# One 8 KB row per partition for the two-chunk weights of a 32-expert block on one Trainium2 core

**Profile.** The page is one execution under the profiler, slowest core; times in us unless marked ns, Lnnn a source line. Parts: engine busy times, 40 slices in busy tenths (PEclk is TensorE's granted clock), DMA queues, the critical chain, the costliest instruction groups (busy, mean ns, idle before and its releaser), DMA issues.

```text
span 1204.1 us, 14297 instructions
## 1 busy us (share of the span) xinstructions
PE 1077.0 (89%) x5340; PEld 475.6 (39%) x5340; DVE 356.3 (30%) x603; ACT 201.9 (17%) x309; POOL 47.2 (4%) x39
## 2 busy tenths in 40 slices
PE   7399888999999999999999999999999999999987
PEld 6299786333333333333333333333333333333333
DVE  5155763522222222222222222222222222222323
ACT  3133743111111111111111111111111111111124
POOL 1050170000000000000000000000000000000000
PEclk9699999899999999999999999999999999999989
DMA  6647559999999999999999999999999999999930
GB/s 221 177 168 280 193 195 382 385 373 417 417 418 418 418 417 418 417 418 418 418 418 418 418 418 418 418 417 418 418 418 418 418 417 418 418 417 417 407 135 35
DMA packets 82448, 440.83 MB, mean 366 GB/s; under 512 B 7192, under 2 KB 11064, under 8 KB 47224
## 3 DMA queue, kind: packets, MB, share of 16 engines
q1 hardware_dynamic: 82184, 440.45, 90.8%
q10 hardware_dynamic: 240, 0.05, 0.0%
HBM read 437.84 MB, written 2.62 MB: 366 GB/s over the span
## 4 chain that ended last, share of the span: by engine, by line
PE 35%; DMA 30%; SPq 28%; DVE 3%; issue 2%; ACT 1%; POOL 1%; DVEq 0%; ACTq 0%
PE ps L710 33%; DMA ring<-in_w_down 27%; SPq L311 16%; SPq L307 12%; DMA ring<-in_w_in 3%; POOL ring_split L480 1%; PE ps L967 1%; DVE mid_split L1199 1%; ACT ring_split L515 0%; DVE ring L1145 0%; PE ps L923 0%; PE ps L848 0%; PE ps L813 0%; DVE mid L1196 0%; SPq L386 0%
## 5 line engine op out<-in xcount | busy, mean ns | idle before, releaser
L710 PE MATMUL ps<-ring,xg 128*64 128x512 f32 x2048 | 447.8, 595 | 0.9 <-DVE xg L1287 0.9
L710 PE MATMUL ps<-ring,mid 128*64 128x512 f32 (+1 forms) x1088 | 272.6, 604 | 68.8 <-DMA ring<-in_w_down 67.4
L710 PEld LDWEIGHTS ps<-ring,xg 128*64 128x64 f32 x2048 | 144.4, 137 | 300.1 <-issue 299.0
L1287 DVE TENSOR_TENSOR xg<-ps,consts 128x512 f32<-128x512 f32 x32 | 22.1, 692 | 672.7 <-PE ps L923 672.7
L710 PEld LDWEIGHTS ps<-ring,mid 128*64 128x64 f32 (+1 forms) x1088 | 77.6, 140 | 241.2 <-DMA ring<-in_w_down 134.2
L622 ACT ACTIVATE gu_sb<-ps 128x1024 f32<-128x1024 f32 x32 | 32.8, 1024 | 448.7 <-PE ps L710 448.7
L710 PE MATMUL ps<-acc_split,ring_split 128*128 128x256 f32 x384 | 72.5, 290 | 21.0 <-DVE ring_split L1092 21.0
L1320 DVE TENSOR_TENSOR acc<-acc,ps 128x1024 f32<-128x1024 f32 x66 | 77.4, 1214 | 12.1 <-PE ps L710 12.1
L710 PEld LDWEIGHTS ps<-acc_split,ring_split 128*128 128x128 f32 x384 | 62.3, 199 | 21.3 <-DVE ring_split L1092 21.2
L632 ACT ACTIVATE y_sb<-ps 128x512 f32<-128x512 f32 x32 | 19.1, 598 | 289.9 <-PE ps L710 289.9
L710 PE MATMUL ps<-y_sb,sel 64*128 64x512 f32 x256 | 63.6, 615 | 0.7 <-ACT y_sb L632 0.7
(11 more groups left out here) (167 smaller groups left out, 628.7 us busy)
## 6 DMA issues: line engine op xcount, KB each, us to landing
ring<-in_w_gate_up SPq DMA_DIRECT2D x256, 1024.0 KB, 20.5
ring<-in_w_down SPq DMA_DIRECT2D x128, 1024.0 KB, 24.0
ring<-in_w_in SPq DMA_DIRECT2D x15, 1024.0 KB, 5.6
ring<-in_w_out SPq DMA_DIRECT2D x4, 1024.0 KB, 4.9
ring<-in_w_ple_gate SPq DMA_DIRECT2D x4, 1024.0 KB, 13.5
ring<-in_w_o_pool SPq DMA_DIRECT2D x2, 1024.0 KB, 7.5
ring<-in_w_o_attn SPq DMA_DIRECT2D x2, 1024.0 KB, 7.2
bias_rows<-xg SPq DMA_DIRECT2D x1, 1536.0 KB
```

What stands on the lines that cost most here:

```text
L710: return pe.matmul(o, l, r, start=start, stop=stop, **kw)
L1287: tt(xg[:, h, :, :].rearrange("p (a c) s -> p a c s", a=2), bank(6).rearrange("p (c a s) -> p a c s", c=4, a=2), consts[:, C_FFN:C_FFN + K ...
```

**Starting point.**

| what | value |
|---|---|
| time, median of 3 runs | 1205.16 us (1203.37 to 1205.65) |
| span of the profiled execution | 1204.1 us |
| TensorE matmul busy | 1077.0 us (89%) |
| VectorE / ScalarE / GpSimd busy | 356.3 / 201.9 / 47.2 us |
| moved by DMA | 440.83 MB, 366 GB/s over the span |
| DMA packets | 82,448, of which 47,224 under 8 KB |
| TensorE waiting for `w_down`, page's group of the down matmuls | 67.4 us |

**Task.**

```python
def run_block(args):                  # tokens of one expert
    tok, wt, e = args
    xb = hf[tok]
    gu = xb @ w_gate_up[e] + b_gate_up[e]          # 1024 x 2048: 8 MB
    glu_in = jnp.minimum(gu[:, 0::2], SWIGLU_LIMIT)
    lin = jnp.clip(gu[:, 1::2], -SWIGLU_LIMIT, SWIGLU_LIMIT)
    hid = (lin + 1) * (glu_in * jax.nn.sigmoid(SWIGLU_ALPHA * glu_in))
    y = hid @ w_down[e] + b_down[e]                # 1024 x 1024: 4 MB
    return y * wt[:, None]
...
x = x + merged @ w_out[i]             # merged: w_o_attn and w_o_pool, 2 MB each
...
x = x + jax.nn.sigmoid(hp @ w_ple_gate[i]) * (p[i] @ w_ple_proj[i])   # w_ple_gate: 4 MB
```

**Modification.** The host lays out `w_down`, `w_ple_gate`, `w_o_attn` and `w_o_pool` in units of 1 MB: for each unit and partition the two 4 KB rows that it receives stand side by side as one 8 KB row. The loads read such a unit as one row per partition. The destination bytes in SBUF, the order of the loads, the waits, the slots and all arithmetic are the same. The diff's other lines remove blank lines.

```diff
         def two_chunks(w, u):
-            return w[2 * u * P:(2 * u + 2) * P, :].rearrange("(j p) n -> p j n", p=P)
+            return w[u].rearrange("p (j n) -> p j n", j=2)
...
             def load_down(e, u, landed):
-                src = w_down[e] if isinstance(e, int) else w_down[bass.ds(e, 1)].rearrange("o d f -> (o d) f")
-                sp.dma_start(slot2(16 + u), two_chunks(src, u)).then_inc(landed, 16)
+                src = w_down[e, u] if isinstance(e, int) else w_down[bass.ds(e, 1), u].rearrange("o p n -> (o p) n")
+                sp.dma_start(ring[:, 16 + u, :], src).then_inc(landed, 16)
...
                     for u in range(4):
-                        src = w_down[bass.ds(e, 1)].rearrange("o d f -> (o d) f")
-                        sp.dma_start(slot2(u), two_chunks(src, u)).then_inc(s_dn_last[u], 16)
+                        src = w_down[bass.ds(e, 1), u].rearrange("o p n -> (o p) n")
+                        sp.dma_start(ring[:, u, :], src).then_inc(s_dn_last[u], 16)
...
+    def units(name, *lead):
+        n = inputs[name].shape[-1]
+        w = f(name, *lead, -1, 2, P, n)
+        return np.ascontiguousarray(np.swapaxes(w, -3, -2)).reshape(*lead, w.shape[len(lead)], P, 2 * n)
...
-        "w_o_attn": f("w_o_attn", AW, D), "w_o_pool": f("w_o_pool", AW, D), 
+        "w_o_attn": units("w_o_attn"), "w_o_pool": units("w_o_pool"),
...
-        "router_b": f("router_b", E), "w_gate_up": f("w_gate_up", E, D, NW), "w_down": f("w_down", E, D, D),
-        "b_down": f("b_down", E, D), "w_ple_gate": f("w_ple_gate", D, D), "w_ple_proj": f("w_ple_proj", PLE, D),
+        "router_b": f("router_b", E), "w_gate_up": f("w_gate_up", E, D, NW), "w_down": units("w_down", E),
+        "b_down": f("b_down", E, D), "w_ple_gate": units("w_ple_gate"), "w_ple_proj": f("w_ple_proj", PLE, D),
```

**Effect.** Faster: a run takes 0.74% less time than it did.

The changed kernel takes 1196.7 us (median of 4 runs, 1194.14 to 1198.01) against 1205.33 us (4 runs): ratio 0.9926, 95% interval 0.9911 to 0.994. That is 8.6 us less.

What follows compares the result with a forecast made beforehand. Weight transfer was taken to bound the kernel between about 380 and 1060 us, TensorE the stages at either end; 28 experts x 0.32 us = 9 us off 1205.2 gave 1196 us, range 1192 to 1201.

Steps and rivals of the forecast that it cites:

- The cause: In the weight stream, 4 KB rows move at 409 GB/s and 8 KB rows at 422: 0.32 us less per expert.
- The place where it counts: From 219 us to TensorE's last wait near 1060 us, an unbroken stream; all saving on the path, 3 us slack per expert.
- The sum: Over the stream from 219 to 1060 us: 28 experts x 0.32 us = 9 us, giving 1196 us.
- The other weights: Down loads after about 1060 us, w_ple_gate and the w_o weights add at most a few tenths.
- The rival: Down stretch's 409 GB/s comes from TensorE and queue, not packet size; time stays 1205 us; chance of within 0.2%: 0.09.

**Why the prediction held.**

**The cause.** It was forecast that 4 KB rows cost more per byte than 8 KB rows and that this sets the time. That is shown. With the new layout but the rows cut to 4 KB, the kernel took 1205.85 us against 1205.06 us before; with 8 KB rows set 32 KB apart it took 1197.64 us; with four 2 KB rows 1221.68 us. The number of rows decides, not their place in memory, as far as it was varied (the two rows of a partition 512 KB or 256 bytes apart, the rows of a load 32 KB apart or adjoining). A row has a fixed cost of about 9.4 ns on its DMA engine, from the expert's period at 8, 4 and 2 KB (29.82, 30.12 and 30.73 us).

The Trainium skill bears on this in "DMA: Bandwidth & Descriptors". Its section "Why small descriptors are slow (HBM only)" states a fixed overhead of about 3 cycles per packet on a bus inside the DMA engine, and beside it 32 bytes of descriptor metadata for each operation. If that bus runs at the 850 MHz that the page gives for the fabric, the 3 cycles are an estimate of 3.5 ns. The runs show 9.4 ns per row, and the measurement decides: by the 3 cycles alone the gain would have been near 3 us, an estimate, where 8.6 us were measured. In its section "iDMA fabric" the page lists 408.7 GB/s for one stream alone of 1 MiB loads with 4 KiB rows. The trace agrees: 409 GB/s in the stretch of 4 KB rows.

**The place where it counts.** It was forecast that the saving is on the path from the start of the long gate-up run to TensorE's last wait near 1060 us, as the DMA engines never idle there and TensorE has about 3 us to spare per expert. The end of that stretch was right: TensorE's last wait for a load ended at 1059.8 us before and at 1049.2 us after. The trace after has the same shape: DMA share 1.01, TensorE idle 2.6 us in 30. The start was not right. The stream that began at 219 us isn't unbroken: its loads wait for slots that TensorE frees, and in 242 to 243 us the DMA engines of the kernel before moved nothing (share 0.55 over 240 to 245 us). It is unbroken from about 246 us. The fill at the start and the end after 1060 us stay bound by TensorE. The time between the same two issues of SyncE, near 269 and near 1110 us, fell by 8.4 us.

**The sum.** It was 28 experts x 0.32 us = 9 us, 1196 us in all; 1196.7 us was measured. Both terms were slightly too high. The count is 27: (1059.8 - 246) / 30.12 us, and SyncE issued the down loads of 27 experts between 258 and 1037 us. The price per expert is 0.30 us by the period over 600 us. It had been taken from rates rounded to whole GB/s in stretches of 8 and 20 us; one GB/s at this rate is 0.024 us on 4.19 MB, enough for the miss. So the sum should have been 27 x 0.30 = 8.1 us, where the traced pair gives 8.4 us and the medians 8.6 us (interval 0.6% to 0.9% of 1205 us). The runs do not resolve the rest.

**The other weights.** Tenths at most were forecast for w_ple_gate, the w_o weights and the down loads after 1060 us. With w_down alone in the new layout the kernel took 1197.62 us, and with only the other three in 8 KB rows 1205.85 us: no effect beyond the spread of the runs, which is wider than some tenths. No run takes the late down loads by themselves.

**The rival.** It was that the lower rate of the down stretch comes from what TensorE and the queue do at that point of the period. That rival fell. With 8 KB down rows every 15 us of the stretch from 440 to 1040 us moves 421 to 423 GB/s, where before the slices swung between 412 and 424; the order of the work is the same. With down rows cut back to 4 KB in the new layout, the stretch is at 418 GB/s again, and with 2 KB rows at 409.

**What to carry to other kernels.**

Where the DMA engines are never idle and the compute engine waits, read the rate in short windows for each kind of load: a difference between kinds of row can be a price per row, and rows times price then estimates the gain before anything is built. A run that changes only the number of rows shows whether it is. Count the rows from where the stream has no more gaps, and not from its first load. Lay weights out on the host so that a partition's share of a load is one run. The step from 4 to 8 KB is small (0.30 of 30.12 us per expert here), a row's price per byte doubles with each halving, and the gain counts only over the loads ahead of the last wait.

**What was not expected of the hardware.**

With fewer rows, more bytes were under way at a time. The median time from issue to landing of a gate-up load was 17.0 us with 2 KB down rows, 20.5 us with 4 KB and 25.8 us with 8 KB, at nearly the same rate. SyncE's waits in 300 to 1100 us moved with it. Before:

```profile
SPq L311 <- PE ps L710: 48.6, 28, 12.3
SPq L307 <- PE ps L710: 24.6, 20, 3.3
```

After:

```profile
SPq L260 <- PE ps L632: 107.9, 81, 4.7
SPq L264 <- PE ps L632: 57.0, 21, 13.4
SPq L338 <- PE ps L632: 15.2, 1, 15.2
```

So SyncE waits more for free slots (TensorE) now. With 2 KB rows these waits were down to 33.1 us, while the issue of four down loads took 22.34 us from 612.45 us; with 4 KB rows it took 14.75 us from 604.45 us. That reads as loads held back by room in the queue when there are more rows. It makes no difference to the time, as the DMA engines were never idle in that stretch either way. What the room is counted in stays open. Rate times median gives an estimate of what is under way: 7.0, 8.6 and 10.9 MB, or about 1,700, 1,400 and 1,330 rows. Neither is constant, and with 8 KB rows free slots are a limit too. Nor does any run tell whether the 9.4 ns of a row pass in the engine, in fetching its descriptor or in the memory.
